# Up-projection of a feed-forward block by Strassen's scheme over pairs of output tiles, with the results and the residual held in DRAM

## The diff under test

The two loops over halves become one loop over 22 pairs of output tiles, with both halves in it. The weights of a pair are a 2x2 matrix of blocks (gate or up tile, by the two halves of the contraction), and the activations are a 2x2 matrix of blocks (the two halves of the contraction, by the two halves of the tokens). Pairs 2 to 21 take seven products of blocks instead of eight; each product is 12 matmuls. Four sums of activation blocks (T1 to T4) are formed once, four sums of weight blocks in every pair, and the results are added up from PSUM on VectorE. Pairs 0 and 1 take eight products, of which four each need only the first half of the tokens. Convolution, SiLU and multiplication now run on 1024 tokens at once. The hidden tiles go to DRAM and come back for the down-projection of each half, where they are split. The residual `x` also goes to DRAM and comes back, because its place is used for other things.

```diff
+UP_BANKS = ((4, 5, 2, 3), (6, 7, 0, 1))
+UP_FIRST = ((0, "B11", 0, True, None), (3, "B11", 1, True, None), (4, "B21", 0, False, ("up.a", "s1")),
+            (5, "B21", 1, False, ("up.a", "s2")), (0, "T1", 2, True, None), (4, "B22", 2, False, None),
+            (3, "T1", 3, True, None), (5, "B22", 3, False, None))
+UP_PRODUCTS = ((0, "B11", 0, True, None), (1, "T3", 1, True, None), (2, "T2", 2, True, None), (3, "T1", 3, True, None),
+               (4, "B21", 0, False, ("up.a", "s1")), (5, "T4", 1, False, ("up.v", "u3")), (6, "B22", 3, False, ("up.v", "c22")))
...
+        self.emit(("up_load", 1))
+        self.products(0, 0)
+        self.emit(("up_s1", 0), ("rms_sum", "ffn1", 2, list(f[2])))
...
+        self.products(0, 1)
+        self.emit(("rms_row", "ffn1", 0, list(f[0])))
...
+        self.emit(*[("up_n", k) for k in range(4)], *[("up_h", 1, g) for g in range(3)], ("up_s2", 0), *[("up_l", 1, g) for g in range(3)],
+                  *[("up_n", k) for k in range(4, 8)])
+        self.products(0, 2, 3)
+        self.emit(("up_c11", 0))
+        self.products(1, 0, 1)
+        self.emit(("up_s1", 1), ("up_T", "T1"), ("up_T", "T3"), ("up_bh", "T1"), ("up_bl", "T1"), ("up_s2", 1), ("up_bh", "B22"),
+                  ("up_T", "T2"), ("up_bl", "B22"), ("up_bh", "T3"), ("up_bl", "T3"), ("up_bh", "T2"), ("up_c21", 0))
+        self.products(1, 2, 3)
+        self.products(0, 4, 5)
...
+    def period(self, p):
...
+        e(mm(0), ("up_c12", p - 1), *[("up_c22", 1)] * (p == 2), ("up_tap0", p - 1), ("up_tap", p - 1), ("up_s1", p), mm(1), mm(2))
+        if n:
+            e(("up_h", n, 0), ("up_silu", p - 1), ("up_S", n), ("up_h", n, 1), ("up_h", n, 2))
...
+        e(("up_mult", p - 1))
...
+        e(("up_store", p - 1), ("up_u", p), mm(3))
+        if n:
+            e(("up_l", n, 0), ("up_c22", p), mm(4), ("up_l", n, 1), mm(5), ("up_c11", p), ("up_l", n, 2), ("up_c21", p), mm(6))
+            if p < 20:
+                e(("up_load", p + 2))
+        else:
+            e(("fetch", q0, 2), *[("hid", 0, k) for k in range(3)], ("up_c22", p), mm(4), *[("hid", 0, k) for k in range(3, 7)],
+              *[("hid_load", 0, k) for k in range(7, 18)], ("fetch", q0, 3), *[("hid_load", 0, k) for k in range(18, 21)], mm(5),
+              ("up_c11", p), ("split", q0, 2), ("up_c21", p), *[("hid", 0, k) for k in range(7, 11)], mm(6),
+              ("up_c12", p), ("up_tap0", p), ("hid", 0, 11), ("up_tap", p), ("up_silu", p), ("hid", 0, 12), ("split", q0, 3), ("hid", 0, 13),
+              ("up_mult", p), ("up_store", p), *[("hid", 0, k) for k in range(14, 22)], ("x_back", 0), ("x_back", 1))
...
+    def up_mm(p, i, b, free, drained):
+        unit, name, _, first, _ = (UP_PRODUCTS if p > 1 else UP_FIRST)[i]
...
+        w.wait_ge(*at("up.v", "lo", p, unit))
...
+        if drained:
+            w.wait_ge(*at(*drained, p))
...
+        for k in range(4):
...
+            pe.matmul(out, whi[:, k, :], hi[k], start=first and k == 0, stop=False, skip_group_check=True)
+            pe.matmul(out, whi[:, k, :], lo[k], start=False, stop=False, skip_group_check=True)
+            x = pe.matmul(out, wlo[:, k, :], hi[k], start=False, stop=(k == 3), skip_group_check=True)
+        x.then_inc(*on("up.pe", "q", p, i))
...
+    def up_S(p):
...
+        v.tensor_tensor(x[1], x[0], x[3], SUB).then_inc(*on("up.v", "S3", p))
+        w.wait_ge(*at(f"ua{p % 2}5", p))
+        v.tensor_tensor(x[3], x[3], x[5], ADD).then_inc(*on("up.v", "S1", p))
+        w.wait_ge(*at("up.v", "S1", p))
+        v.tensor_tensor(x[2], x[3], x[0], SUB).then_inc(*on("up.v", "S2", p))
...
+        v.tensor_tensor(x[6], x[4], x[2], SUB).then_inc(*on("up.v", "S4", p))
...
+    def up_u(p):
...
+        v.tensor_tensor(m.u2, bank(B[2]), m.u2, ADD).then_inc(*on("up.v", "u2", p))
...
+        v.tensor_tensor(m.U[:, 1, :], bank(B[1]), m.u2, ADD).then_inc(*on("up.v", "u3", p))
...
+    def up_tap(p):
+        O = m.O[p % 2]
+        w.wait_ge(*at("up.a", "tap0", p))
+        for i in (1, 2):
+            v.scalar_tensor_tensor(out=O, in0=v3(m.padg[:, i:i + 1024], 2), scalar=m.col("fw", 3 * p + i), in1=O, op0=MUL,
+                                   op1=ADD).then_inc(*on("up.v", f"tap{i}", p))
...
-        self.run(self.ffn(0))
-        self.mark("up0")
-        self.together(T("down0"), self.rms("ffn1"))
-        self.mark("down0")
-        self.run(self.ffn(1))
-        self.mark("up1")
+        self.ups()
+        self.run(self.downs())
```

More of the change, by code:

```diff
@@ L286, in first @@
         self.lows = [f32(W0 + 12288, 4096), f32(W0 + 4096, 4096)]
[L287 to L290, removed]
+        self.XR = v3(self.SR[1][:, :], 8)
+        t1, t2, t3, t4 = (W0 + a for a in (23552, 0, 4096, 27648))
+        self.T1, self.T2, self.T3, self.T4 = (f32(a, 2048) for a in (t1, t2, t3, t4))
@@ new lines, in first @@
+        self.B22 = self.XT[:, 0:8:2, 0:512]
+        self.xsq = [self.XT[:, k, 0:512] for k in range(8)]
+        self.n0 = [f32(a + 512 * k, 512) for a in (t1, t4) for k in range(4)]
+        self.n1 = [f32(t3 + 512 * k, 512) for k in range(4)] + [self.XT[:, 2 * k, 0:512] for k in range(4)]
+        self.whole = {n: (self.f32r(a, 2048), self.f32r(a + 2048, 2048)) for n, a in (("T1", t1), ("T2", t2), ("T3", t3), ("T4", t4))}
+        self.whole["B22"] = (self.XR[:, 0:8:2, 0:512], self.XR[:, 1:8:2, 0:512])
@@ new lines, in first @@
+        part = lambda a: [self.f32r(a + 512 * k, 512) for k in range(4)]
+        self.operand = {n: (part(a + 2048), part(a)) for n, a in (("T1", t1), ("T2", t2), ("T3", t3), ("T4", t4))}
+        self.operand["B11"], self.operand["B21"] = ([x[4 * i:4 * i + 4] for x in self.HB[0:2]] for i in range(2))
+        self.operand["B22"] = ([self.XR[:, 2 * k + 1, 0:512] for k in range(4)], [self.XR[:, 2 * k, 0:512] for k in range(4)])
+        self.padg = work(31744, 1026)
+        self.u2 = f32(G0 + 3072, 512)
@@ new lines, in first @@
+        self.U, self.O = self.XT[:, 0:2, 512:1024], [self.XT[:, 2 * i:2 * i + 2, 512:1024] for i in (1, 2)]
+        place = [[W0 + 16384 + 1024 * k if k < 11 else W0 + 8192 + 1024 * (k - 11) if k < 18 else W0 + 27648 + 1024 * (k - 18)
+                  for k in range(22)]]
+        place.append([W0 + 1024 * k if k < 8 else W0 + 31744 if k == 8 else place[0][k - 9 if k < 20 else k - 2] for k in range(22)])
+        self.dhi, self.dlo, self.draw = ([[g(a + o, 512) for a in x] for x in place]
+                                         for g, o in ((self.f32r, 512), (self.f32r, 0), (f32, 0)))
@@ L292, in second, with up_unit @@
+    def up_unit(self, views, p, i, part, n=1):
+        a = G0 + 1024 * ((i + 4) % 8) if p % 2 else W0 + 16384 + 1024 * i
+        return self.seen(views, a, 1024 * n).rearrange("p (u h m) -> p u h m", u=n, h=2)[:, :, part, :]
     def second(self):
@@ L407, in tables @@
             wait=lambda t, h=h: [("gemm.v", "ev", f"out{h}", t)])
[L408 to L411, removed]
+        job(f"down{h}", d["w_down"], 0, 128, 8, (m.dhi[h], m.dlo[h]), lambda k, h=h: [("hid.v", "lo", h, k)], "add",
             "gemm.v", K=22, dst=lambda t, h=h: m.xs[h][t], half=h, cut=4,
-            wait=lambda t, h=h: [("gemm.v", "ev", f"o{h}", t)])
+            wait=lambda t, h=h: [(f"xb{h}", 0)])
         w, src, ok = d["w_in2"], m.H2[h], normed(f"n2{h}")
@@ L560, in work @@
                 "ml_v": [("pe", 1.7), ("v", 2.7)], "ml_n": [("pe", 3.7), ("a", 0.7), ("v", 2.2)]}[name]
+    if name == "up_add":
+        return [("v", (1.25, 1.25, 1.4, 0.7)[x[0]])]
+    if name in ("up_h", "up_l"):
+        return [("a" if name == "up_h" else "v", 0.65 * (1 + (x[1] > 1)))]
+    if name == "up_sq":
+        return [("a", 0.65)]
     if name[:6] == "gates_":
@@ L966, in memory, with o_tiles, ahead @@
         self.done.add("kv")
[L968 to L973, removed]
+    def o_tiles(self):
+        for t in range(8):
+            yield from self.gemmT("o1", t, 1)
+            self.done.add(("o1", t))
+    def ahead(self):
+        for g in range(3):
+            yield [("up_h", 0, g), ("up_l", 0, g)]
+        for k in range(8):
+            yield from self.after(("o1", k))
+            yield [("keep", 1, k), ("up_sq", k), *[("up_add", i) for i, last in enumerate((3, 5, 6, 7)) if last == k]]
@@ new lines, in product, with products, drains @@
+    def product(self, p, i):
+        unit, name, at, first, drained = (UP_PRODUCTS if p > 1 else UP_FIRST)[i]
+        b = UP_BANKS[p % 2][at]
+        return ("up_mm", p, i, b, list(self.frees[b]) if first else [], drained)
+    def products(self, p, *which):
+        self.emit(*[self.product(p, i) for i in which])
+    def drains(self, p):
+        events = [("up.a", "c11", p), ("up.a", "c21", p), ("up.v", "c12", p), ("up.v", "c22", p)] if p < 2 else [
+            ("up.a", "c11", p), ("up.v", "c21", p), ("up.v", "u2", p), ("up.v", "c12", p)]
+        for b, e in zip(UP_BANKS[p % 2], events):
+            self.frees[b] = [e]
@@ new lines, in period @@
+    def period(self, p):
+        n = p + 1 if p < 21 else None
```

(313 more changed lines are left out.)

51 lines of the change are left out of this document (34 added, 17 removed).

## The computation

```python
hf = rmsnorm(x, norm_ffn_g[l])                                 # 1024 tokens x 1024
u = hf @ w_up[l]                                               # 1024 x 5632
g = causal_depthwise_conv(u[..., :D_FF], conv_ffn_w[l], conv_ffn_b[l])   # D_FF = 2816, width 3
x = x + (jax.nn.silu(g) * u[..., D_FF:]) @ w_down[l]
```

## Where the time went without the edit

| | before |
| --- | --- |
| time, median of 3 runs (lowest to highest) | 2525.68 us (2524.72 to 2525.71) |
| span of the profiled execution (no time of its own was kept beside it) | 2522.8 us |
| TensorE matmul busy | 2393.5 us (95%), 17918 instructions |
| VectorE busy | 1404.0 us (56%), 2453 instructions |
| ScalarE busy | 931.4 us (37%), 1547 instructions |
| chain that ended last | PE 87%, DVE 8%, ACT 2%, DMA 2% |
| DMA moved | 230.94 MB, mean 92 GB/s |
| weights of the up-projection | 88 transfers of 512 KB, 3.8 us to land, issued from 805.1 to 1400.4 us |

### One profiled run, no edit

How to read it: one execution, slowest core, us unless ns; L and a number is a source line. 1 busy time by engine, 2 the same in 40 slices (tenths; PEclk the granted TensorE clock), 3 DMA queues, 4 the chain that set the end, 5 groups by cost and what they waited for, 6 DMA issues and landing times.

```text
span 2522.8 us, 41303 instructions
## 1 busy us (share of the span) xinstructions
PE 2393.5 (95%) x17918; PEld 1955.1 (77%) x17918; DVE 1404.0 (56%) x2453; ACT 931.4 (37%) x1547; POOL 79.0 (3%) x61
## 2 busy tenths in 40 slices
PE   7999978999999999999999999899999998888879
PEld 5777757788888888888888888678787777677757
DVE  5574866555345555543555554655455557676643
ACT  3445443444333333422333433353232233343341
POOL 0000000000000000000000000011000003100000
PEclk9999988999999999999999999999999999899989
DMA  6443310543113333333333334333222212111034
GB/s 201 126 147 101 93 34 27 156 128 116 51 51 92 94 99 99 92 93 102 97 96 100 94 89 135 113 97 108 90 72 78 71 35 95 37 42 42 2 117 150
DMA packets 358188, 230.94 MB, mean 92 GB/s; under 512 B 9460, under 2 KB 332148, under 8 KB 357880
## 3 DMA queue, kind: packets, MB, share of 16 engines
q1 hardware_dynamic: 355272, 222.74, 29.4%
q10 hardware_dynamic: 2736, 5.57, 0.6%
HBM read 210.45 MB, written 17.83 MB: 90 GB/s over the span
## 4 chain that ended last, share of the span: by engine, by line
PE 87%; DVE 8%; ACT 2%; DMA 2%; issue 1%; SPq 0%; ACTq 0%; DVEq 0%
PE PS L1355 21%; PE PS L1356 20%; PE PS L1357 20%; PE PS L1750 4%; PE PS L1341 3%; PE PS L1375 1%; PE PS L1377 1%; PE PS L1376 1%; PE PS L1667 1%; PE PS L1621 1%; PE PS L1596 1%; PE PS L1688 1%; PE PS L1633 1%; DVE SR L1881 1%; DVE SB L2335 1%
## 5 line engine op out<-in xcount | busy, mean ns | idle before, releaser
L1355 PE MATMUL PS<-SR 128*128 128x512 f32 (+1 forms) x2400 | 957.8, 399 | 36.0 <-DVE SR L1881 32.2
L1357 PE MATMUL PS<-SR 128*128 128x512 f32 (+1 forms) x2400 | 934.6, 389 | 0.0
L1356 PE MATMUL PS<-SR 128*128 128x512 f32 (+1 forms) x2400 | 934.3, 389 | 0.0
L1881 DVE TENSOR_TENSOR SR<-SB,SR 128x1024 fp32r<-128x1024 f32 (+1 forms) x328 | 396.4, 1210 | 401.7 <-ACT SR L2587 400.8
L1355 PEld LDWEIGHTS PS<-SR 128*128 128x128 f32 x2400 | 453.1, 189 | 146.7 <-DVE SR L1881 34.4
L1357 PEld LDWEIGHTS PS<-SR 128*128 128x128 f32 x2400 | 452.7, 189 | 95.6
L1356 PEld LDWEIGHTS PS<-SR 128*128 128x128 f32 x2400 | 453.5, 189 | 88.2 <-issue 1.9
L2587 ACT ACTIVATE SR<-SB 128x1024 fp32r<-128x1024 f32 (+1 forms) x328 | 339.1, 1036 | 275.0 <-DMA SB<-in_w_down 102.5
L1750 PEld LDWEIGHTS PS<-SB 64*64 64x64 f32 x4096 | 128.2, 136 | 39.5 <-issue 22.8
L1750 PE MATMUL PS<-SB 64*64 64x64 f32 x4096 | 141.4, 222 | 11.4 <-DVE SB L2468 8.0
L1341 PE MATMUL PS<-SB 128*128 128x128 f32 (+2 forms) x688 | 108.6, 297 | 28.4 <-DVE SB L2346 10.6
(11 more groups left out here) (269 smaller groups left out, 2470.3 us busy)
## 6 DMA issues: line engine op xcount, KB each, us to landing
SB<-in_w_in SPq DMA_DIRECT2D x110, 512.0 KB, 3.9
SB<-in_w_up SPq DMA_DIRECT2D x88, 512.0 KB, 3.8
SB<-in_w_out SPq DMA_DIRECT2D x32, 512.0 KB, 4.4
SB<-in_w_down SPq DMA_DIRECT2D x32, 512.0 KB, 4.2
SB<-in_w_ada SPq DMA_DIRECT2D x12, 1024.0 KB, 6.4
asides<-SB SPq DMA_DIRECT2D x36, 256.0 KB, 2.6
SB<-in_wkv SPq DMA_DIRECT2D x16, 512.0 KB, 4.0
SB<-in_wq SPq DMA_DIRECT2D x16, 512.0 KB, 4.3
```

The lines of the kernel that those rows point to most:

```text
L1355: pe.matmul(out, whi[:, k - k0, :], hi[k], start=(k == 0), stop=False)
L1356: pe.matmul(out, whi[:, k - k0, :], lo[k], start=False, stop=False)
L1357: i = pe.matmul(out, wlo[:, k - k0, :], hi[k], start=False, stop=(k == j.K - 1))
L1881: v.tensor_tensor(m.f32r(a, kn * cn), m.f32(a, kn * cn), m.f32r(a + 1024, kn * cn).bitcast(F32), SUB).then_inc(*on("split.v", p))
```

## Expected

The prediction took TensorE to bound the kernel in the up-projection: 54 us of matmuls saved, less about 7 us lost at the ends, made 47 us and 2480 us, with a range of 2466 to 2512.

## On the chip

Run time went down by 0.51%.

| | before | after |
| --- | --- | --- |
| time, median (lowest to highest) | 2525.3 us of 4 runs (2524.72 to 2525.71) | 2513.1 us of 4 runs (2511.67 to 2513.26) |
| ratio, 95% interval | | 0.9949 [0.9935, 0.9963] |
| span of the profiled execution (its own time) | 2522.8 us | 2510.0 us (2511.67 us) |
| VectorE busy | 1404.0 us | 1477.2 us |
| DMA moved | 230.94 MB | 239.05 MB |

The kernel is faster by 12.2 to 12.8 us, where 47 us were forecast. The first fence has lines of the page after: busy times, the chain that ended last, and the transfers of weights and hidden tiles that changed (KB each, median us from issue to landing).

The account below looks back on a forecast made before the run.

Parts of the forecast that it names:

- 47 us were forecast: Whole kernel: net saving of 54 us less about 7 us lost at the ends, giving 2480 us.
- 240 matmuls of 0.226 us go, 54 us, all on the chain that sets the end: Up-projection on TensorE: twenty pairs each drop one product of 12 matmuls, saving 54 us.
- VectorE needs 14.5 us of work a pair, and TensorE keeps the lead: Steady pairs: VectorE's 14.5 us plus about 1.5 us idle fit within TensorE's 19.0 us.
- The forecast's way to end slower: Steady pairs: VectorE's waits take 22.5 us a pair, above 21.7 for 96 matmuls; about 2545 us; slower chance 0.09.
- 3 to 6 us lost before the product with B22: Second half's normalisation and operand sums: roughly 29 us of VectorE against about 25 us of other products stall TensorE.
- 1 to 4 us at the last pair, for convolution, product and split: Before the end of the first down tile: the last pair's convolution, product and split add 1 to 4 us.
- Net: 54 less about 7: Whole kernel: 54 us saved in matmuls, about 7 us lost at the ends, 47 us net.
- The lower end of the range, 2466 us: Whole kernel: fastest time in the predicted range of 2466 to 2512 us.
- the 2480 that were forecast with small seams: Whole kernel: predicted time of 2480 us, with about 7 us lost at the ends.

## Review

### Why the prediction was wrong

The main cause of the measured outcome: the seven products save 54 us, all of it on the path, and 41 us of them are given back in four stalls of TensorE at the seams of the up-projection: at the normalisation of each half (4.9 and 4.6 us of wait) and at the start of each half's down-projection (15.4 and 5.6 us), 31 us of waits in all, and 10 us of matmuls at half clock right after the longer ones. The largest stall is not the arithmetic's but the transfer queue's: the weights of the down-projection stood behind 4 MB of residual that the change brings back from DRAM. With that residual brought back in 16 pieces behind the weights, and nothing else changed, the kernel took 2499.2 instead of 2513.1 us.

Point by point:

- *240 matmuls of 0.226 us go, 54 us, all on the chain that sets the end.* Right. With one product in each of the twenty pairs done twice the kernel took 2567.3 us, 54.2 more than the changed one.
- *VectorE needs 14.5 us of work a pair, and TensorE keeps the lead.* Right. In 300 us of the steady stretch, 15.8 pairs of 19.0 us, VectorE was busy 217 us, 13.7 a pair, and TensorE had no gap. The forecast's way to end slower, a chain on VectorE of 22.5 us a pair, did not come.
- *3 to 6 us lost before the product with B22 (the second half of the tokens by the second half of the contraction), since 29 us of VectorE stand against 25 us of products.* Wrong place, and too small. That wait was 0.3 us, since TensorE was late too: it had stood 4.6 us for the sums of squares of the second half, which a single product covers now, and ran the next matmuls at half clock, 3.1 us; together about 8 us. Before the change these sums were woven into a down-projection. The prediction named the normalisation, but put its cost only on VectorE, as if products covered all of it.
- *1 to 4 us at the last pair, for convolution, product and split.* Right for what it named: the waits for hidden tiles were 2.8 us.
- *Net: 54 less about 7.* This is the step that failed: the loss at the ends, put at 7 us, was 41. It counted arithmetic at the seams and left out the transfers, which the diff shows: residual out, residual in, the hidden tiles back in 44 halves, all on the one queue that also brings the weights. With the first half of the residual sent out in pieces instead of one transfer of 2 MB, the kernel took 2505.8 us, 7.3 less; with the residual brought back behind the weights, 13.9 less. The sum also left out the order of steps on ScalarE at the start of the second down-projection, 5.6 us of wait, which an earlier split of the weights, made together with these two edits, brought down to 2.5. And it took no account of the clock, 10 of the 41 us. The lower end of the range, 2466 us, lay below the 2471 that the full saving alone would give, so that no term of the sum stood for it.
- With these three edits together the kernel took 2487.05 us, against the 2480 that were forecast with small seams. What is left there is the second half's normalisation, 4.6 us of wait and the half clock behind it, and 5.6 us of shorter waits, one of which (2.5 us) has slow matmuls behind it too. No run took the second half's normalisation away, so its share is read from the trace alone.

### What to carry to other kernels

When a change moves data to DRAM and back, lay its transfers into the order of the queue that also brings the weights, and ask at each seam what stands ahead of the next weights and what the queue itself is waiting for; here 4 MB, for which the next 90 us had room, made a wait of 12.6 us in front of the weights, and one of 1.3 us was left when they came behind. A large transfer that is needed late goes out in pieces behind what is needed soon. And where a loop over halves becomes one loop, look for the work that covered the second half's start: it is gone from there, and a stall that shows then can cost more than its wait (here 4.6 us of wait and 2.5 us of slow matmuls behind it).

### What the runs showed of the hardware

The half clock was not expected. In the changed kernel, after waits of 4.6 to 12.6 us, the granted clock of TensorE was at 0.50, that is 1.2 GHz, for the next 8 to 13 matmuls of 512 columns, with a step of 0.43 us against 0.227 at full clock; after waits of up to 1.5 us it was not. So each of the four stalls cost about 1.2 to 1.5 times its wait. The fall need not come at once: in the kernel with all three edits a wait of 2.5 us was followed by 5 matmuls at about the full step, and then by 7 at 0.43 us. The Trainium skill, in "TensorE: Matmul & The Clock Gate", section "Wait — 56ns, not 53.3ns?", gives 426.7 ns from one matmul of 512 columns to the next at the low level, and 215.7 ns at the high one. The trace agrees with the first; at full clock it shows 226 to 227 ns in this kernel, with a weight load before every matmul, and the measurement decides.

Weights that land 3.6 us after their issue, in the median, took 11.3 us behind two transfers of 2 MB from the same queue. The Trainium skill, in "DMA: Bandwidth & Descriptors", section "Queues, rings and completion order", says that each engine consumes the descriptors of a ring in ring order; the 11.3 us of this trace agree, though it does not show single descriptors.
